# A pair gather on four banks, and expert outputs added to token rows in DRAM by an indirect transfer

### What does this kernel compute?

```python
def moe_swiglu(x, w_router, w_gate, w_up, w_down):
    logits = (x @ w_router).astype(jnp.float32)
    top_vals, top_idx = lax.top_k(logits, TOP_K)
    gates = jax.nn.softmax(top_vals, axis=-1)
    gate_full = jnp.sum(jax.nn.one_hot(top_idx, N_EXPERTS) * gates[..., None], axis=1)
    y = jnp.zeros_like(x)
    for e in range(N_EXPERTS):
        y = y + gate_full[:, e:e + 1] * swiglu(x, w_gate[e], w_up[e], w_down[e])
    return y
# h = h + moe_swiglu(rmsnorm(h, g), ...), then a final rmsnorm of the 256 tokens
```

### What was edited?

Three things are changed, all in the expert part.

**The gather gets four banks** (5, 6, 7 and 1), one for each part. The wait between the parts is gone. Parts 2 and 3 and the norms move up: they now stand behind the turn of the seventh step, inside the down product of the sixth step, and ACT's and DVE's evictions of all parts move one and two groups up.

**The output of every round but the last** is written by ACT as one float32 tile `y` and handed to POOL, which adds its 128 rows to the rows of a DRAM tensor `acc` by an indirect transfer that adds at its destination. `acc` holds the tokens' rows (stored from `h_tok` ahead of the loop) and 128 spare rows, to which empty slots go. Ahead of the last adds SP loads `acc` back into `h_tok`. The row numbers `slot_at` come from two small DVE instructions per round (`rows_of`, at step 8); their inputs come out of the same product as the gates, which now has three columns. Scatter, `y_lo` and DVE's additions remain for the last round alone, and PE turns `pick` only in the odd rounds.

**New waits.** DVE's `rows_of` and ACT's `keep_rows` wait until the add of the round before has landed (`acc_added`).

```diff
+GATHER_BANK = (5, 6, 7, 1)
             def gather(pair, parts):
                 for part in parts:
-                    b = 5 + part % 2
-                    if part >= 2:
-                        pe.wait_ge(xg_lo_ready, KT * pair + 2 * (part - 1))
+                    b = GATHER_BANK[part]
...
                         if n == STEPS - 2 and a == 0:
                             turn_hidden(r, STEPS - 1)
+                            if h:
+                                gather_next((2, 3))
...
-                        if n == 0 and h == 0:
-                            with pe.If(i > 0):
-                                scatter(r - 1)
...
-                        elif n == 0:
-                            scatter(r - 1)
...
                         if n == 0:
-                            pe.wait_ge(scatter_added, 5 + 4 * r)
                             pe.wait_ge(gate_col_ready, r + 1)
+                            if h:
+                                for t in range(NT):
+                                    pe.transpose(bank[:, 7, t * P:(t + 1) * P],
+                                                 pick[:, t, h * P:(h + 1) * P].bitcast(F32), ident[:])
                             for t in range(NT):
-                                pe.transpose(bank[:, 7, t * P:(t + 1) * P],
-                                             pick[:, t, h * P:(h + 1) * P].bitcast(F32), ident[:])
-                            for t in range(NT):
-                                m = pe.matmul(bank[:, 7, 256:257], pick[:, t, h * P:(h + 1) * P].bitcast(F32),
-                                              gate_col[:, t:t + 1], start=t == 0, stop=t == NT - 1)
+                                m = pe.matmul(bank[:, 7, 256:259], pick[:, t, h * P:(h + 1) * P].bitcast(F32),
+                                              token_cols[:, t, :], start=t == 0, stop=t == NT - 1)
...
-                    if h:
-                        gather_next((2, 3))
-                    expert_down(r, STEPS - 1)
+                    expert_down(r, h, STEPS - 1)
             keep_clock(0, 4)
-            scatter(2 * end - 1)
+            scatter()
# ACT, the end of a round
+                def keep_rows(r, info):
+                    act.wait_ge(slots_ready, info)
+                    act.wait_ge(acc_added, 16 * r + 16)
+                    act.wait_ge(y_part, r + 1)
+                    act.activation(y[:, 0, :], bank[:, 3, :], ACT.Copy, scale=slot_info[:, 0:1]).then_inc(y_ready, 1)
+                    act.wait_ge(weights_done, MOE + FFN_G + FFN_G * r)
+                    act.activation(y[:, 1, :], bank[:, 4, :], ACT.Copy, scale=slot_info[:, 0:1]).then_inc(y_ready, 1)
# DVE, at step 8 of each round
+            def rows_of(r):
+                dve.wait_ge(spare_ready, 2 + 2 * NT)
+                dve.wait_ge(acc_added, 16 * r + 16)
+                dve.tensor_scalar(slot_row[:, 0:1], slot_info[:, 2:3], spare[:, 1:2], spare[:, 0:1], ALU.mult,
+                                  ALU.add).then_inc(slot_row_ready, 1)
+                dve.wait_ge(slot_row_ready, r + 1)
+                dve.tensor_tensor(slot_at[:], slot_row[:, 0:1], slot_info[:, 1:2],
+                                  ALU.add).then_inc(slot_at_ready, 1)
# POOL
+            def add_rows(r):
+                pool.wait_ge(y_ready, 2 * r + 4)
+                pool.wait_ge(slot_at_ready, r + 2)
+                pool.wait_ge(acc_added, 16 * r + 16)
+                pool.indirect_dma_start(acc[:], bass.IndirectOffsetOnAxis(ap=slot_at[:, 0:1], axis=0),
+                                        y[:].rearrange("p c m -> p (c m)"), None,
+                                        compute_op=ALU.add).then_inc(acc_added, 16)
# SP, behind the last weight load
+            sp.wait_ge(acc_added, 32 * end)
+            sp.dma_start(h_tok[:], acc[0:NT * P, :].rearrange("(t p) m -> p t m", p=P)).then_inc(acc_loaded, 16)
```

More of the change, by code:

```diff
@@ L459, in _ @@
                                    ALU.add).then_inc(tok_square_sum, 1)
+            pool.iota(spare[:, 0:1], [[0, 1]], base=SEQ, channel_multiplier=1,
+                      allow_small_or_imprecise_dtypes=True).then_inc(spare_ready, 1)
+            pool.iota(spare[:, 1:2], [[0, 1]], base=-SEQ, channel_multiplier=-1,
+                      allow_small_or_imprecise_dtypes=True).then_inc(spare_ready, 1)
+            for t in range(NT):
+                pool.iota(token_cols[:, t, 1:2], [[0, 1]], base=t * P, channel_multiplier=1,
+                          allow_small_or_imprecise_dtypes=True).then_inc(spare_ready, 1)
+                pool.memset(token_cols[:, t, 2:3], 1.0).then_inc(spare_ready, 1)
+            def add_rows(r):
[5 more added lines that the diff above has]
+                                        compute_op=ALU.add).then_inc(acc_added, 16)
+            pool.wait_ge(route_step, ROUTED)
+            end = pool.value_load(rounds[0:1, 0:1], min_val=EXPERTS // 2, max_val=EXPERTS)
+            pool.wait_ge(h_tok_ready, 2 * NT)
+            pool.dma_start(acc[0:NT * P, :].rearrange("(t p) m -> p t m", p=P), h_tok[:]).then_inc(acc_added, 16)
+            for r in range(EXPERTS - 1):
+                add_rows(r)
+            for e in range(EXPERTS // 2, EXPERTS):
+                with pool.If(end > e):
+                    add_rows(2 * e - 1)
+                    add_rows(2 * e)
+                with pool.Else():
+                    pool.nop()
+                pool.nop()
         @block.tensor
@@ L866, in gather_next @@
                             pe.wait_ge(pick_ready, 2 * NT * i + 4 * NT)
-                            slot_norms()
                         gather(i + 1, parts)
+                        if 0 not in parts:
+                            pe.wait_ge(e_silu_ready, 1 + STEPS * (2 * i + 2))
+                            slot_norms(0)
                     with pe.Else():
@@ L1131, in gathered_high, with slot_norms @@
                 for k in range(2):
[L1132 removed]
+                    act.activation(xg_hi[:, 2 * part + k, :], bank[:, GATHER_BANK[part], 2 * P * k:2 * P * (k + 1)],
                                    ACT.Copy, scale=gain[:, 3, 2 * part + k:2 * part + k + 1]).then_inc(xg_hi_ready, 1)
[L1135 removed]
+            def slot_norms(pair, b):
                 act.wait_ge(norms_psum, pair + 1)
[L1137 to L1141 removed]
+                act.activation(slot_rstd[:], bank[:, b, 0:2], ACT.Copy).then_inc(slot_rstd_ready, 1)
+            gathered_high(0, 0)
+            gathered_high(0, 1)
+            slot_norms(0, FILL[2])
+            gathered_high(0, 2)
+            gathered_high(0, 3)
             act.nop().then_inc(e_silu_ready, 1)
+            act.nop().then_inc(y_ready, 2)
             split(MOE + 2)
@@ L1201, in _ @@
                             act.nop()
-                    act.wait_ge(slots_ready, 2 * r + 2)
-                    act.wait_ge(y_part, r + 1)
-                    act.activation(y_hi[:, 0, :], bank[:, 3, :], ACT.Copy, scale=slot_gate[:]).then_inc(y_hi_ready, 1)
-                    act.wait_ge(weights_done, MOE + FFN_G + FFN_G * r)
-                    act.activation(y_hi[:, 1, :], bank[:, 4, :], ACT.Copy, scale=slot_gate[:]).then_inc(y_hi_ready, 1)
+                    if h == 0:
+                        keep_rows(r, 3 * i + 1)
+                    else:
+                        with act.If(i < end - 1):
+                            keep_rows(r, 3 * i + 3)
+                        with act.Else():
+                            last_rows_high(r, 3 * i + 3)
+                        act.nop()
                     if h == 0:
@@ L1658, in _ @@
                             dve.nop()
-                    for c in range(2):
-                        dve.wait_ge(y_hi_ready, 2 * r + c + 1)
-                        dve.scalar_tensor_tensor(y_lo[:, c, :], bank[:, 3 + c, :], slot_gate[:],
-                                                 y_hi[:, c, :].bitcast(F32), ALU.mult,
-                                                 ALU.subtract).then_inc(y_lo_ready, 1)
                     if h == 0:
@@ L1671, in _ @@
                         dve.nop()
-            add_round(2 * end - 1)
+            for c in range(2):
+                dve.wait_ge(y_hi_ready, c + 1)
+                dve.scalar_tensor_tensor(y_lo[:, c, :], bank[:, 3 + c, :], slot_info[:, 0:1],
+                                         y_hi[:, c, :].bitcast(F32), ALU.mult, ALU.subtract).then_inc(y_lo_ready, 1)
+            dve.wait_ge(acc_loaded, 16)
+            for c in range(2):
+                for t in range(NT):
+                    dve.wait_ge(scattered_psum, 2 * c + t + 1)
+                    dve.tensor_tensor(h_tok[:, t, 512 * c:512 * c + 512], h_tok[:, t, 512 * c:512 * c + 512],
+                                      bank[:, (5, 6, 7, 2)[2 * c + t], :], ALU.add).then_inc(scatter_added, 1)
             dve.wait_ge(tok_sum_ready, 2 * NT)
```

109 lines of the change are left out of this document (56 added, 53 removed).

### What does the profiler show before the change?

How to read it: one execution, slowest core, us unless ns; L and a number is a source line. 1 busy time by engine, 2 the same in 40 slices (tenths; PEclk the granted TensorE clock), 3 DMA queues, 4 the chain that set the end, 5 groups by cost and what they waited for, 6 DMA issues and landing times.

```text
span 1471.1 us, 21330 instructions
## 1 busy us (share of the span) xinstructions
PE 1431.3 (97%) x7906; PEld 1234.5 (84%) x7906; DVE 1163.5 (79%) x1018; ACT 935.7 (64%) x817; POOL 18.4 (1%) x42
## 2 busy tenths in 40 slices
PE   8999999999999999998999999899999989999997
PEld 7899999999898888887888888788888878888886
DVE  7676555667667889887888988688898868888886
ACT  5554333335557777775777777577777757777775
POOL 3000000000010000000000000000000000000000
PEclk9999999999999999999999999999999999999999
DMA  9335544444317999998699999879999987999992
GB/s 363 127 115 176 191 178 173 172 172 144 115 59 272 377 359 364 348 368 341 257 377 361 357 350 374 326 272 366 365 352 360 372 314 287 360 370 358 349 381 96
DMA packets 59796, 419.92 MB, mean 285 GB/s; under 512 B 7216, under 2 KB 7216, under 8 KB 9264
## 3 DMA queue, kind: packets, MB, share of 16 engines
q1 hardware_dynamic: 59696, 418.54, 75.6%
HBM read 417.46 MB, written 1.05 MB: 284 GB/s over the span
## 4 chain that ended last, share of the span: by engine, by line
PE 91%; DVE 3%; ACT 2%; issue 2%; DMA 0%; SPq 0%; DVEq 0%; ACTq 0%
PE bank L466 28%; PE bank L468 28%; PE bank L467 28%; PE bank L860 2%; PE bank L792 1%; ACT w_hi L923 1%; DVE w_lo L1232 1%; PE bank L645 1%; PE bank L628 0%; DMA h_t<-x_t 0%; PE bank L617 0%; PE bank L810 0%; PE bank L811 0%; DVE xn_lo L1238 0%; ACT xg_hi L1132 0%
## 5 line engine op out<-in xcount | busy, mean ns | idle before, releaser
L1232 DVE TENSOR_TENSOR w_lo<-raw,w_hi 128x2048 fp32r<-128x2048 f32 x394 | 896.3, 2288 | 210.9 <-ACT w_hi L923 210.0
L923 ACT ACTIVATE w_hi<-raw 128x2048 fp32r<-128x2048 f32 x394 | 753.7, 1916 | 191.7 <-PE bank L468 190.3
L466 PE MATMUL bank<-w_hi,xg_hi 128*128 128x512 f32 x896 | 354.3, 395 | 1.2 <-DVE w_lo L1232 0.9
L468 PE MATMUL bank<-w_hi,xg_lo 128*128 128x512 f32 x896 | 349.5, 390 | 0.0
L467 PE MATMUL bank<-w_lo,xg_hi 128*128 128x512 f32 x896 | 349.0, 390 | 0.0
L468 PEld LDWEIGHTS bank<-w_hi,xg_lo 128*128 128x128 f32 x896 | 168.2, 188 | 35.7
L466 PEld LDWEIGHTS bank<-w_hi,xg_hi 128*128 128x128 f32 x896 | 168.3, 188 | 35.3 <-DVE w_lo L1232 1.3
L467 PEld LDWEIGHTS bank<-w_lo,xg_hi 128*128 128x128 f32 x896 | 168.4, 188 | 33.6
L466 PE MATMUL bank<-xn_hi,w_hi 128*128 128x272 f32 (+1 forms) x608 | 179.3, 295 | 2.6 <-DVE w_lo L1416 2.2
L466 PE MATMUL bank<-w_hi,ht_hi 128*128 128x512 f32 x448 | 179.5, 401 | 0.0
L468 PE MATMUL bank<-w_hi,ht_lo 128*128 128x512 f32 x448 | 177.6, 396 | 0.0
(11 more groups left out here) (191 smaller groups left out, 1257.5 us busy)
## 6 DMA issues: line engine op xcount, KB each, us to landing
raw<-w_moe SPq DMA_DIRECT2D x336, 1024.0 KB, 7.0
raw<-w_ffn SPq DMA_DIRECT2D x42, 1024.0 KB, 4.8
raw<-w_mix SPq DMA_DIRECT2D x16, 1024.0 KB, 5.0
h_t<-x_t SPq DMA_DIRECT2D x4, 272.0 KB, 4.5
raw<-w_mix SPq DMA_DIRECT2D x4, 256.0 KB, 5.6
raw<-w_mix SPq DMA_DIRECT2D x2, 512.0 KB, 8.3
out<-n_tok SPq DMA_DIRECT2D x4, 256.0 KB, 2.1
pw<-pool_w SPq DMA_DIRECT2D x1, 512.0 KB, 9.9
```

What stands on the lines that cost most here:

```text
L466: pe.matmul(o, a_hi, b_hi, start=start, stop=False)
L468: return pe.matmul(o, a_lo, b_hi, start=False, stop=stop)
L923: act.activation(w_hi[:, g % SPLIT, :], raw[:, g % RAW, :], ACT.Copy).then_inc(hi_ready, 1)
L1232: dve.tensor_tensor(w_lo[:, g % SPLIT, :], raw[:, g % RAW, :], w_hi[:, g % SPLIT, :].bitcast(F32), ALU.subtract).then_inc(lo_ready, 1)
```

### How long did it take before?

| | |
|---|---|
| median of 3 runs | 1471.69 us (1470.82 to 1472.78) |
| the profiled execution, its own time | 1473.21 us |
| its span in the profile | 1471.1 us |
| PE busy | 1431.3 us, 97% of the span |
| DVE, ACT, POOL busy | 1163.5, 935.7, 18.4 us |
| HBM read, written | 417.46 MB, 1.05 MB |
| loads of expert weights | 336 of 1024 KB, all from SP |

### What was predicted before the run?

PE, busy 97% of the span, was taken as the bound. Gains of 18.3 + 4.8 + 13.2 + 0.9 = 37.2 us from 1473.2 gave 1436.0, less 1.5 for the runs' median: 1434.5 us, range 1430 to 1456 (0.83).

### Did it help?

The edit saved 1.3% of the run time.

| us | before | changed | ratio, 95% interval |
|---|---|---|---|
| median of the runs | 1472.24 (4 runs) | 1452.97 (4 runs) | 0.9869 [0.9848, 0.9891] |
| the profiled execution | 1473.2 | 1455.98 | |
| its span | 1471.1 | 1454.2 | |

The changed kernel is 19.3 us faster by the medians. The forecast was 1434.5: the time lies inside its range, 1430 to 1456, but about half of the expected gain is missing. Part 1 of the page and the stretches answer to the earlier trace rows (PE, PEld, DVE, ACT, POOL busy, PEclk, DMA share, GB/s); the last three stretches are the eight us from PE's first product on behind each of the three pair changes.

The account below looks back on a forecast made before the run.

Parts of the forecast that it names:

- waits for `xg_lo`: Between gather parts 1 and 2, at three pair changes, PE's waits of 6.1 us each would go: 18.3 us gained.
- half clock at the pair changes: Gather parts 2 and 3 would run at full clock once PE no longer waits: 1.60 us, three times, 4.8 gained.
- seven scatters: At the ends of seven of eight rounds, PE's scatter products of 1.88 us each would go: 13.2 us gained.
- four turns of `pick`: PE's turns of 0.22 us each would go in four rounds: 0.9 us gained.
- POOL's hold: Rival at each add: POOL's instruction takes 5.2 us, making DVE 2.9 late in seven rounds: 1454.8 us; chance 0.08.
- What is late next at this place?: At the pair change, evictions and next weights were counted ready 1.2 us ahead of PE, so nothing was charged.
- The wait moves instead of going: Rival at three pair changes: crowded evictions make the next pair's first weights 4.2 us late: 12.6, so 1447; chance 0.09.
- The loss of cover: At a round's change, without the scatter ahead, slack for `w_lo` falls from 2.3 us to 0.45 but still holds.
- The slow add: Rival at step 8: an add lasts 36.8 us against 28 allowed, DVE waits: 61.6 us more, 1496; chance 0.10.
- The collision that was priced: At each add, POOL and two-input DVE instructions block each other: nothing at 1.3 us, 2.1 in all at 2.6.
- The DMA bound: Rival across pairs: at 362 GB/s, loads and adds take 252 us a pair: 26.6 more, so 1461; chance 0.07.
- The text's own alarm: Inside a round, PE's busy share falling from 1.00 without a named rival's sign would prove the prediction wrong at its root.

Follow-up runs that it names:

- `xg` put back: The changed kernel with `xg_hi` and `xg_lo` returned to their SBUF addresses of before, `ht_hi` and `ht_lo` left where the change put them: 1438.63 us, ratio 0.9766.
- the two pads: The kernel before with only 64 bytes added ahead of the large tiles and 32 more ahead of `slot_rstd`, giving the changed kernel's tile addresses: 1480.1 us, ratio 1.0052.
- the sweep: The changed kernel with 768 more products behind the loop, the stationary or the moving tile starting 0 to 480 bytes further on: 1629.96 us in one run.
- the added copies: The kernel before with two 1 MB DRAM-to-DRAM transfers started by POOL at each of the three pair changes: 1481.5 us, ratio 1.0073.

### Why was the prediction half right?

The sum, term by term, from the two profiled executions (1473.2 - 1455.98 = 17.2 us):

| term | forecast | found |
|---|---|---|
| waits for `xg_lo` | 18.3 | 18.3 |
| half clock at the pair changes | 4.8 | -0.5 |
| seven scatters | 13.2 | 13.2 |
| four turns of `pick` | 0.9 | 0.9 |
| PE's jump | 0 | -8.0 |
| hidden products, slower | 0 | -15.9 |
| down products, faster | 0 | 6.2 |
| sum | 37.2 | 14.2 |

The scatters and turns are taken as forecast: the products are gone, and what they took was not measured again. The terms found are 3.0 us short of the 17.2. Of these 0.9 lie ahead of the loop, whose first product starts at 447.39 us where it started at 448.26; the rest is in no term.

That the time lies in the range is luck. Its upper part was drawn for POOL's hold and for the moved wait of weights, and neither came; the two losses that did come, 8.0 and 15.9 us, had been put at nothing, and so had the gain of 6.2.

**The gather's wait** went as forecast, all 18.3 us of it. The step that failed is the next one: "What is late next at this place? ... I take nothing for this place". The text counted the evictions and the weights to 1.2 us of slack, and these were on time; it left out PE's own jump, which lies between the last down product and the next pair. That jump had a row in the trace of before, 3.35 us under a queue of 4.0. What couldn't be read there is that it takes 6.3 us as soon as the DMA engines are busy, and they had been idle only because of the wait that the change removes. The rival "The wait moves instead of going" had the place and nearly the price (12.6 us; 8.0 came, and 6.4 by the clock), but another cause.

**The clock.** "With no wait the clock should not fall" failed with it: it fell behind the new gaps. The price before was a little low, since it counted 16 gather products and some down products behind them ran at half clock too. From the first product behind each wait on, the kernel before shows these stretches:

```profile
694.20:702.20 8.00, 8.00 (x34) 7.16 (x35) 0.72 (x2) 1.19 (x1) 0.00 (x0) 0.74 0.38 138
950.39:958.39 8.00, 8.00 (x35) 7.15 (x36) 0.72 (x2) 1.25 (x1) 0.00 (x0) 0.76 0.41 138
1206.56:1214.56 8.00, 8.00 (x35) 7.17 (x36) 0.73 (x2) 1.33 (x1) 0.00 (x0) 0.77 0.37 135
```

Of 8 us at 0.74, 0.76 and 0.77 PE lost 5.8 us; after, at 0.79, 0.79 and 0.62, it lost 6.4 (the stretches of the result). With less rounding that is 5.9 and 6.4, the -0.5 of the table: as much was lost behind the gaps as behind the waits, and the forecast's 4.8 did not come. The clock does not fall behind every such gap: with `xg` put back, two of the three have half clock behind them.

**The scatter and the turns.** The adds alone brought 2.6 us (1471.58 to 1469.0). With 9.7 for the moved tiles this is 12.3, with the 7.4 that the two pads cost it is 10.0, against the forecast's 14.1 for scatters and turns. The term holds within 2 to 4 us, of which the adds' traffic may be 2; what it lacks is the line for the moved tiles. The text listed what each new instruction costs and nothing for where the new tiles lie.

**The loss of cover** at a round's change cost nothing, as forecast: PE's weight loads wait 1.8 us for `w_lo` in the whole loop, where they waited 3.2.

**POOL and DVE.** POOL's add takes 1.94 us; the forecast had 1.3 to 5.2 and a free allowance of 2.3. Line L490, and `w_lo` on DVE, whose longest was 2295 ns before:

```profile
L490 POOL DMA_INDIRECT acc<-y,slot_at x7: 1933/1940/2051, 570.5 to 1322.7; - x7
...
DMA to landing us min/median/max: 10.6/11.0/11.6
```

```profile
L1298 DVE TENSOR_TENSOR w_lo<-raw,w_hi x394: 2278/2292/2296, 19.6 to 1436.8; 128x2048 fp32r<-128x2048 f32 x197
```

DVE and POOL in order of time at the first add:

```profile
568.73 2.29 DVE L1298 TENSOR_TENSOR w_lo<-raw,w_hi 128x2048 fp32r<-128x2048 f32 x1 [0.45 <-ACT w_hi L964]
...
570.52 2.05 POOL L490 DMA_INDIRECT acc<-y,slot_at  x1 [127.69 <-ACT y L1241]
572.05 2.29 DVE L1298 TENSOR_TENSOR w_lo<-raw,w_hi 128x2048 fp32r<-128x2048 f32 x1 [1.03 <-ACT w_hi L964]
```

The add overlaps the `w_lo` ahead of it and the one behind it, and neither `w_lo` is longer than before. The collision that was priced from the earlier trace rows doesn't show. The Trainium skill, "SBUF — State Buffer", section "Who interferes with whom", says that a DVE instruction with two SBUF inputs contends with a GpSimd instruction that reads SBUF. `w_lo` has two such inputs, and beside the add no contention shows, 2.29 us as ever.

**The slow add** was the rival on the other side, from 33.3 us on. An add lands in 11.0 us, 11.6 at the most, and DVE has no wait in front of `slot_row`:

```profile
595.52 2.28 DVE L1298 TENSOR_TENSOR w_lo<-raw,w_hi 128x2048 fp32r<-128x2048 f32 x1
597.72 0.27 DVE L1621 TENSOR_SCALAR slot_row<-slot_info,spare 128x1 f32<-128x1 f32 x1
```

**The DMA bound** did not come: 372 and 373 GB/s over 120 us with PE waiting for no load (above). The figure of about 358 in the Trainium skill ("DMA: Bandwidth & Descriptors", "Specifications"), by which the gain would have been all but gone, is below what these stretches moved, with one core running the kernel.

The text's own alarm, PE's busy share falling inside a round, could not ring: a product that starts later behind the one before counts as busy.

### What carries over to other kernels?

When a change takes a wait away, ask what the wait had kept quiet: here PE's wait of 6 us had let the DMA engines come to rest, and that rest had hidden the jump at the loop's end, so look up the jump's row and the DMA share over it, and write the loop out if its rounds are known. A new small tile moves every tile behind it; keep the large tiles where they were, or set each pair of matmul operands at a distance measured to be fast. Where PE is busy for all of a stretch, compare the time of the same products before and after, since the busy share says nothing about their pace.

### What did the runs show of the hardware that was not expected?

- The pace of a product of 128x128 by 128x512 in fp32r follows the distance between its two SBUF operands, modulo 256 bytes: 226.7 to 227.7 ns at 0, 229.2 to 229.4 at 192, 232.2 to 234.1 elsewhere, in the sweep with every other engine at rest.
- PE's jump back takes 3.3 to 3.9 us where the DMA engines rest (the kernel before, the same with moved tiles, the add alone) and 6.0 to 6.7 beside transfers (the changed kernel, the gather alone, the added copies). PE's queue hides the first 4.0. ACT stands idle for 2.4 to 2.8 us at its own, once PE's loop is written out.
- An indirect add of 128 rows of 4 KB lands 10.6 to 11.6 us after its issue, beside weight loads at full rate.
